# More expert weights converted to bf16 in DRAM ahead of the expert walk, and a new order for routing and opening work

### What does this kernel compute?

```python
for l in range(DEPTH):                       # DEPTH = 2, D_MODEL = 1024
    z = x @ w_in[l] + b_in[l]                # -> u, v, a, g, 512 wide each
    y_a = gelu(u) * (tril(W_s) @ norm(gelu(v)) + b_s)      # chunks of 128 positions
    y_b = silu(groupnorm(causal_conv31(a * sigmoid(g))))   # depthwise
    x = layer_norm(ALPHA * x + concat(y_a, y_b) @ w_out[l] + b_out[l])
    # router: softmax scores; best group of 4 experts by its top-2 sum,
    # then the top-2 experts in it, gates renormalised
    h = silu(x @ w_gate[l, e]) * (x @ w_up[l, e])          # only the two chosen e
    x = layer_norm(ALPHA * x + sum_e gate_e * (h @ w_down[l, e]))
```

### What was edited?

- `STAGED` is experts 4 to 15 of the walk's order, not eight of them: 36 units per layer go through wst, not 24, and the 12 loads that GpSimd issued in the walk (`WALK`) are gone. The conversions are spread over turns 0 to 7 (`CONVERTED`), and up to 8 are in flight (`NST`), not 6.
- SyncE starts loading staged units once the gather of expert 1 has landed (`xi`), not once the token table is there (`tcol_`).
- In the mixer the convolution's first half is issued ahead of parameter work, the routing's matmuls stand behind the transposes (at the tail behind the float32 transposes and logits), and the routing's VectorE part at the tail is moved too. In layer 1 both halves of block 1's convolution are computed in turn 0.
- Parameter work of layer 0 (`params_b`, `pidx_mm`, `rows_of_bias`, one of the convolution matrices) moves from turn -1 to turn 0; two weight loads go behind `mask_spatial`.
- The last tile's output projection writes PSUM banks 3 and 4, not 6 and 7.
- At the end of the mixer two directly loaded units go behind the last scatter of slots. Some semaphores get families of their own per engine.

```diff
--- before.py
+++ after.py
@@ -31,19 +31,18 @@
 SLOT0 = (0, 3)
-STAGED = (4, 5, 7, 8, 10, 11, 13, 14)
+STAGED = tuple(range(4, 16))
 ORDER = tuple((q % 4) * 4 + q // 4 for q in range(16))
...
-SLOTTED = {3: (0,), 5: (1, 2), 8: (3, 4), 9: (5, 6, 7)}
-
-WALK = {1: 18, 2: 19, 3: 20, 4: 27, 5: 28, 6: 29, 7: 36, 8: 37, 9: 38, 10: 45, 11: 46, 12: 47}
-
-CONVERTED = (3, 3, 4, 4, 4, 3, 3)
+SLOTTED = {3: (0,), 5: (1, 2), 8: (3, 4), 9: (5,), 10: (6, 7)}
+
+CONVERTED = (4, 5, 5, 5, 5, 4, 4, 4)
 NX = 10
+NST = 8
@@ -68,7 +67,7 @@
                         ("route", "rx rexp eb cnt gab flag p_route tcol tcol_ p_gate"),
-                        ("final", "flv fmean fin fsum fsq flr"), ("xl", "fl"), ("small_", "out"), ("fill", "gseg"), ("l1", "l2"), ("gv", "vv"), ("sq", "gln gr gth sq"), ("p_u", "p_u p_v"), ("st", "st"), ("lv", "lv2"), ("lr", "lr2")):
+                        ("x32", "p_lg p_x32"), ("ms", "ms0 ms"), ("gn", "gn1 gn"), ("res", "res lv"), ("final", "flv fmean fin fsum fsq flr"), ("xl", "fl"), ("small_", "out"), ("fill", "gseg"), ("l1", "l2"), ("gv", "vv"), ("sq", "gln gr gth sq"), ("p_u", "p_u p_v"), ("st", "st"), ("lv", "lv2"), ("lr", "lr2")):
     for _name in _names.split():
@@ -340,6 +339,9 @@
+        def out_bank(b, j):
+            return 3 if (b, j) == (LAST, 1) else 6
+
         def bc3(a2, k):
@@ -566,8 +568,9 @@
                 y = M.yT[b % 2]
+                bank0 = out_bank(b, j)
                 for half in range(2):
-                    was = claim(6 + half, "res", l, b, j)
+                    was = claim(bank0 + half, "res", l, b, j)
                     if was:
@@ -579,8 +582,8 @@
                     for k in range(8):
-                        pe.matmul(ps[:, 6 + half, :], y[:, k, j * 128:(j + 1) * 128], M.wo[half][:, k, :], start=k == 0, stop=False)
-                    ins = pe.matmul(ps[:, 6 + half, :], onesb[0:65, :], brow[:, 512 + half * 512:1024 + half * 512],
+                        pe.matmul(ps[:, bank0 + half, :], y[:, k, j * 128:(j + 1) * 128], M.wo[half][:, k, :], start=k == 0, stop=False)
+                    ins = pe.matmul(ps[:, bank0 + half, :], onesb[0:65, :], brow[:, 512 + half * 512:1024 + half * 512],
                                     start=False, stop=True)
@@ -631,8 +634,6 @@
                             tr(0, 1, j, t)
-                    if (l, i) == (1, 1):
-                        conv(l, i, 0)
                     if blk(i + 1):
@@ -640,11 +641,14 @@
                             p_proj(l, i + 1, cc)
-                    if l == 0 and i == -1:
+                    if full(l, i) and (l, i) != (1, 1):
+                        conv(l, i, 0)
+                    if (l, i) == (1, 0):
+                        conv(1, 1, 0)
+                        conv(1, 1, 1)
+                    if (l, i) == (0, 0):
                         params_b(0)
                         pidx_mm()
-                    if full(l, i) and (l, i) != (1, 1):
-                        conv(l, i, 0)
                     if full(l, i - 1):
@@ -653,16 +657,16 @@
                         out(l, i - 1, 1)
-                    for g in groups:
-                        if GROUPS[g][-1] + 2 == i:
-                            route(l, g)
                     if full(l, i):
...
                             tr(l, i + 2, j, t)
-                    if full(l, i):
+                    for g in groups:
+                        if GROUPS[g][-1] + 2 == i and i <= LAST:
+                            route(l, g)
+                    if full(l, i) and (l, i) != (1, 1):
                         conv(l, i, 1)
@@ -673,6 +677,9 @@
                         x32(l, i - 1, 1)
+                    for g in groups:
+                        if GROUPS[g][-1] + 2 == i and i > LAST:
+                            route(l, g)
                     if l == 0 and i == -2:
@@ -925,6 +932,8 @@
                         tanh_h(l, i + 1, 3)
+                    if (l, i) == (0, 0):
+                        conv_matrix_2()
                     for g in groups:
@@ -933,9 +942,7 @@
                             gelu_v(l, i, j)
-                    if l == 0 and i == -1:
-                        conv_matrix_2()
-                    elif blk(i + 2):
+                    if blk(i + 2) and (l, i) != (0, -1):
                         for j, _ in tiles_of(i + 2):
@@ -1162,7 +1169,7 @@
                 dve.wait_ge(*at("xc", l, i))
-                stt(xt2, xt2, ALPHA, ps[:, 6:8, :], ALU.mult, ALU.add).then_inc(*on("res", l, b, j))
+                stt(xt2, xt2, ALPHA, ps[:, out_bank(b, j):out_bank(b, j) + 2, :], ALU.mult, ALU.add).then_inc(*on("res", l, b, j))
                 dve.wait_ge(*at("res", l, b, j))
@@ -1413,15 +1420,16 @@
                         h_out(l, i + 1, 3)
-                    if l == 0 and i == -1:
+                    if (l, i) == (0, -1):
                         conv_matrices(0, 1)
+                    if (l, i) == (0, 0):
+                        rows_of_bias(0)
                         params_b(0)
                         pidx_copy()
-                        rows_of_bias(0)
                     if l == 1 and blk(i + 2):
...
                     for g in groups:
-                        if GROUPS[g][-1] + 2 == i:
+                        if GROUPS[g][-1] + 2 == i and i <= LAST:
                             route_b(l, g)
@@ -1444,6 +1452,7 @@
                         if GROUPS[g][-1] + 2 == i and i > LAST:
+                            route_b(l, g)
                             route_c(l, g)
@@ -1602,10 +1611,11 @@
                 u = staged_units[n]
-                if l > 0 or n >= 6:
-                    was = (l, n - 6) if n >= 6 else (0, n + 18)
-                    pool.wait_ge(*at("st", was[0], staged_units[was[1]]))
-                pool.dma_start(out=halves(wst[l][n]), in_=halves(usrc[l][u])).then_inc(*land("st", n % 6, l, u))
+                if n >= NST:
+                    pool.wait_ge(*at("st", l, staged_units[n - NST]))
+                elif l > 0:
+                    pool.wait_ge(*at("st", 0, staged_units[-1 - (len(staged_units) - 1 - n) % NST]))
+                pool.dma_start(out=halves(wst[l][n]), in_=halves(usrc[l][u])).then_inc(*land("st", n % NST, l, u))
@@ -1728,16 +1738,17 @@
                         pool.memset(mixbuf[0].hb[0][:, :, 0:30], 0.0).then_inc(*on("halo0", 0))
-                        pool.wait_ge(*at("small_", 2))
-                        for q in (3, 2, 4, 5):
-                            load_mixer(0, q)
-                        mask_spatial(0)
+                        load_mixer(0, 3)
+                        load_mixer(0, 2)
                     if full(l, i - 1):
...
                     if l == 0 and i == -1:
+                        mask_spatial(0)
+                        load_mixer(0, 4)
+                        load_mixer(0, 5)
                         last_conv_matrix()
@@ -1779,10 +1790,12 @@
                     if i == LAST:
-                        for u in ((5, 6, 7, 8), (4, 5, 6, 7))[l]:
+                        for u in ((5, 6), (4, 5))[l]:
                             load_unit(l, u)
...
                 slot_scatter(l, LAST)
+                for u in ((7, 8), (6, 7))[l]:
+                    load_unit(l, u)
@@ -1823,8 +1836,6 @@
                         mask_spatial(l + 1)
-                    if e in WALK:
-                        load_unit(l, WALK[e])
                     scatter_add(l, e)
@@ -1959,10 +1970,10 @@
                         sp.wait_ge(*at(*ev))
-                sp.dma_start(out=units[s], in_=wst[l][n]).then_inc(*land("staged", n % 12, l, u))
+                sp.dma_start(out=units[s], in_=wst[l][n]).then_inc(*land("staged", n % 15, l, u))
             def experts(l):
-                sp.wait_ge(*at("tcol_", l))
+                sp.wait_ge(*at("xi", l, 1, 2))
                 for u in staged_units:
```

### What did one profiled run look like?

The page is one execution under the profiler, slowest core; times in us unless marked ns, Lnnn a source line. Parts: engine busy times, 40 slices in busy tenths (PEclk is TensorE's granted clock), DMA queues, the critical chain, the costliest instruction groups (busy, mean ns, idle before and its releaser), DMA issues.

```text
span 1822.0 us, 29467 instructions; the slowest of 8 cores (1783.6 to 1822.0 us)
## 1 busy us (share of the span) xinstructions
PE 1325.3 (73%) x9566; PEld 951.9 (52%) x9566; DVE 834.3 (46%) x1985; ACT 582.8 (32%) x916; POOL 639.3 (35%) x760
## 2 busy tenths in 40 slices
PE   2998989989517767788348986999872667669920
PEld 2777767766304544555137764777641445446510
DVE  5454655464522322435245657566463223123337
ACT  3353444434102222232124543454320212123325
POOL 4233224224332533434123332342252333334423
PEclk9899989998658987899669988999885788789965
DMA  9999998942959999999549998775076999999674
GB/s 185 154 128 147 132 143 107 117 96 40 164 117 221 223 217 201 210 207 171 136 105 119 112 131 162 112 116 132 20 128 110 246 213 207 230 233 183 124 215 199
DMA packets 65156, 283.08 MB, mean 155 GB/s; under 512 B 17502, under 2 KB 19030, under 8 KB 49612
## 3 DMA queue, kind: packets, MB, share of 16 engines
q0 software_dynamic: 34560, 164.11, 60.7%
q1 hardware_dynamic: 30156, 116.42, 21.0%
q10 hardware_dynamic: 256, 0.20, 0.1%
HBM read 333.82 MB, written 135.17 MB: 257 GB/s over the span
## 4 chain that ended last, share of the span: by engine, by line
PE 47%; DMA 20%; DVE 14%; issue 11%; ACT 3%; POOL 3%; DVEq 1%; another core or an unknown queue 0%; SPq 0%; POOLq 0%; ACTq 0%
DMA arena<-x1b,tcol 16%; PE ps L536 10%; PE ps L751 5%; PE ps L608 4%; PE ps L582 4%; PE ps L706 4%; PE ps L709 4%; PE ps L486 3%; PE ps L488 3%; DVE arena L1050 3%; DMA x1d<-arena,tcol 2%; DVE rsc L1053 2%; POOL lnr L1581 2%; PE ps L694 2%; PE ps L515 2%
## 5 line engine op out<-in xcount | busy, mean ns | idle before, releaser
L1806 POOL DMA_INDIRECT x1d<-arena,tcol x96 | 153.3, 1597 | 377.4 <-ACT arena L994 231.9
L536 PE MATMUL ps<-arena 128*128 128x256 bf16 (+1 forms) x2108 | 243.3, 278 | 0.0
L536 PEld LDWEIGHTS ps<-arena 128*128 128x128 bf16 x2108 | 206.0, 100 | 31.5
L706 PE MATMUL ps<-arena 128*128 128x384 bf16 (+1 forms) x1024 | 166.1, 307 | 27.2 <-DVE arena L1053 18.1
L1581 POOL TENSOR_TENSOR lnr<-lnmv,mhalf 128x1 f32<-128x1 f32 x66 | 84.1, 1274 | 263.4 <-DVE lnmv L1046 232.8
L1053 DVE TENSOR_TENSOR arena<-arena,ps 128x384 bf16<-128x384 f32 x128 | 70.6, 553 | 215.7 <-PE ps L709 197.6
L709 PE MATMUL ps<-arena 128*128 128x384 bf16 (+1 forms) x1024 | 164.9, 305 | 1.8 <-issue 1.8
L694 PE MATMUL ps<-identb,arena 128*128 128x128 bf16 x768 | 63.1, 245 | 139.4 <-DMA arena<-x1b,tcol 138.9
L582 PE MATMUL ps<-arena 128*128 128x512 bf16 x528 | 134.1, 399 | 21.6 <-DVE arena L1050 21.5
L983 ACT ACTIVATE arena<-ps 128x384 f32<-128x384 f32 x128 | 62.9, 491 | 241.6 <-PE ps L706 223.9
L706 PEld LDWEIGHTS ps<-arena 128*128 128x128 bf16 x1024 | 100.9, 100 | 73.3 <-issue 32.8
(11 more groups left out here) (185 smaller groups left out, 2189.6 us busy)
## 6 DMA issues: line engine op xcount, KB each, us to landing
arena<-wst SPq DMA_DIRECT2D x48, 1024.0 KB, 19.9
x1d<-arena SPq DMA_DIRECT2D x33, 512.0 KB, 18.4
arena<-x1d SPq DMA_DIRECT2D x33, 512.0 KB, 9.1
wst<-w_gate POOLq DMA_DIRECT2D x16, 1024.0 KB, 21.4
wst<-w_up POOLq DMA_DIRECT2D x16, 1024.0 KB, 24.9
wst<-w_down POOLq DMA_DIRECT2D x16, 1024.0 KB, 34.1
arena<-w_gate POOLq DMA_DIRECT2D x16, 1024.0 KB
arena<-w_up POOLq DMA_DIRECT2D x16, 1024.0 KB, 29.7
```

Source lines behind the costliest of these rows:

```text
L536: ins = pe.matmul(ps[:, bank, q * 256:q * 256 + n], M.Dk[cc][:, k, :], M.hb[b % 2][:, cc, k:k + n], start=k == 0, stop=k == CW - 1)
L706: ins = pe.matmul(ps[:, pg, 0:n], Wg[:, k, fc * 128:(fc + 1) * 128], xg[:, k, 0:n], start=k == 0, stop=k == 7)
L1806: pool.indirect_dma_start(out=x1d, out_offset=bass.IndirectOffsetOnAxis(ap=tcol[:, q:q + 1], axis=0), in_=yo_b[n % NYO], in_offset=None, b ...
```

### What were the times without the change?

| | |
|---|---|
| time, median of 3 runs | 1815.14 us (1811.19 to 1890.39) |
| profiled execution, its own time | 1823.51 us |
| profiled execution, span of the slowest core (core 3) | 1822.0 us |
| spans of the 8 cores | 1783.6 to 1822.0 us |
| PE / PEld busy | 1325.3 us (73%) / 951.9 us (52%) |
| DVE / ACT / POOL busy | 834.3 / 582.8 / 639.3 us |
| DMA | 283.08 MB, mean 155 GB/s |
| mean granted TensorE clock, core 3 | 0.840 of full speed |

### Faster or slower?

New time over old: 1.0638, so slower.

The changed kernel takes 1924.83 us (median of 4 runs, 1916.4 to 1941.66), the kernel before in the same comparison 1813.16 us: ratio 1.0638, 95% interval 1.0591 to 1.0684. It is 6.4% slower.

A forecast was written before the change was run, and what follows sets the result against it. The prediction took the walk as bound by DMA and the mixer by PE. Walks -55 us, mixers +10 and opening, routing order and banks -3 summed to -48 us: 1767 us, 8 times in 10 between 1728 and 1812 us.

The forecast's parts named there:

- so they fit: Mixer: 12 more conversions per layer, at least 85 us of DMA, fit in about 65 us free late plus the tails.
- The price of a conversion: Mixer: a 1.05 MB unit costs 7.1 us on the software queue, at 6.7 us per MB.
- The later loads of x: Mixer: later x loads and weight loads, charged together with the added conversions at 5 us per layer.
- The walk: Both walks: 12 units move from 7.1 to 3.4 us each, 44 us less DMA per walk, 55 us of time saved.
- The first walk: Walk of layer 0: 30 us of the 44 us less DMA shows as time, since dependent waits of PE remain.
- The rival named: Mixer: five conversions a turn outrun the queue, GpSimd waits some 6 us in 16 turns, about 1880 us; slower, chance 0.10.
- The opening, the routing order, the banks: Opening, routing order and spare PSUM banks together give back perhaps 3 us.

### Why was the prediction wrong?

The prediction was 1767 us (1728 to 1812) and faster; 1924.83 us was measured.

**The main cause.** The 12 further conversions a layer (a weight unit each, float32 to bf16, DRAM to DRAM, on GpSimd's DMA queue) are more than the turns of the mixer leave to the DMA engines. While they queue, the mixer's own loads and stores land late, and the mixer stands. With 12 conversions a layer left out and everything else of the change in place, the mixers fell from 601.9 and 566.8 us to 533.7 and 522.0 us and the kernel to 0.989 of before; with the staging put back it ran at 1.002, and with the staging alone on the kernel before at 1.050. That a backlog is enough, without one byte more, was shown by pressing the 24 conversions of the kernel before into five turns: mixers 73.5 and 51.7 us longer, beside stretches with the engines at 0.09. There, from 135 to 270 us, both queues moved 701 packets, of 20 KB for the conversions and 3 KB for the mixer's transfers, and a 512 KB store of the mixer took 106.2 us to land; with no conversions beside it, it took 2.7 us. (That run also allowed 8 conversions in flight, not 6. So did the run with 12 left out, whose mixers were short, but at three or four a turn; with five a turn the limit was not varied alone.) How much of the changed kernel's delay is the crowding of single turns and how much the larger sum was not separated: its 36 conversions spread as four in each of nine turns gave mixers of 588.4 and 580.7 us, no cure.

**The failed step: "so they fit".** The prediction compared at least 85 us of further DMA time with about 65 us free in one late stretch and some at each tail, and charged 5 us a layer. The measured charge was 75.6 and 50.3 us. Three things were wrong in it.

- The free time was in the wrong place. It came after the conversions. The sum over the stage did not ask whether one turn's conversions end within the turn. In the kernel before, from 90 to 360 us, the conversions' queue moved 22.56 MB in 79.0% of the time and the mixer's queue 11.67 MB in 15.4%:

```profile
q0 software_dynamic: 1344, 22.56, 79.0%
q1 hardware_dynamic: 3854, 11.67, 15.4%
```

  That is 9.45 and 3.56 us per MB (of a conversion only the bf16 bytes written are counted, not the float32 bytes read). A unit of 1.05 MB is 9.9 us; the six transfers of a turn (two tiles, each loaded, stored in float32 and stored in bf16: 2.62 MB) are 9.3 us. As a turn took about 47.5 us (the first conversions of turns 1 and 6 were issued at 92.18 and 329.62 us), 3.4 conversions a turn need 43 us, four 49 us and five 59 us, as an estimate. The kernel before averages 3.4; the change 4.5.

```profile
92.18 0.63 POOL L1608 DMA_DIRECT2D wst<-w_gate  x1 [0.22 <-issue]
...
329.62 0.63 POOL L1608 DMA_DIRECT2D wst<-w_gate  x1 [0.29 <-issue]
```

  At this price the sum over the stage was tight too: with 119 us for 12 conversions the DMA time of the mixers before, 429 and 378 us, comes to 548 us in a mixer of 530 us and 497 us in one of 525 us. That asks for 18 us in layer 0 and nothing in layer 1, where the mixers grew by 75.6 and 50.3 us; the larger part is the waiting.
- The price of a conversion was too low, 7.1 us for a measured 9.9 us. The mean of the software queue was taken over gathers, scatter-adds and direct loads as well. The trace of before could show this: from 180 to 270 us, in the mixer, it reads 136 GB/s at a DMA share of 0.97, and from 540 to 630 us, in the walk, 222 GB/s at 1.00.
- The later loads of x were put at almost nothing, 5 us a layer with everything else. The mixer's transfers need only 9.3 us of a turn, yet among queued conversions, from 100 to 210 us, a load of x took 87.9 us and a store of x1 94.6 us to land in the changed kernel (medians of 2 and 3). So GpSimd, after issuing five conversions at 193 us, came to the next batch at 288 us, two turns' time for one:

```profile
193.18 0.59 POOL L1618 DMA_DIRECT2D wst<-w_down  x1 [0.29 <-issue]
...
287.93 0.62 POOL L1618 DMA_DIRECT2D wst<-w_up  x1 [0.28 <-issue]
```

**The walk.** Here the mechanism held. The prediction had 44 us less DMA time in each walk; the slowest cores show about 48 us less. PE's waits for gathered rows fell with it, from 138.9 to 77.5 us over both walks:

```profile
PE ps L694 <- DMA arena<-x1b,tcol: 138.9, 29, 16.2
```

```profile
PE ps L701 <- DMA arena<-x1b,tcol: 77.5, 32, 7.7
```

The prediction turned the DMA time into 30 and 25 us of time; measured were 18.8 and 23.9 us, 42.7 for 55. The first walk is the mis-sized term. Its DMA share is down from 0.94 to 0.84 and PE still idles 69 us of it (90 before), so DMA no longer limits all of it; what else does was not tested. With 12 conversions left out, so that the mixers were not delayed, the walks gave 10.8 and 24.2 us, and the kernel was 1.1% faster than before, not the 3% forecast.

**The rival named.** The strongest way to slower that the prediction named was that five a turn outrun the queue. That was right, but it was priced by GpSimd's waits on earlier conversions (16 turns of 6 us, 1880 us in all) and given too little weight, a chance of 0.10. Those waits are 29.6 us; the mixer stood instead on ACT and DVE, whose waits for loads of x, loads of x1d and stores of x1b rose from 39.1 to 160.3 us on the slowest cores.

**The opening, the routing order, the banks.** Forecast was a gain of 3 us; the part of the change without the staging measured 1.0017 (0.9981 to 1.0052), no gain that can be seen.

Left open: why the full change costs 1.3 points more than its staging alone; whether 36 conversions can be placed in the mixer at all without delaying it; and how much of the delay would go if the mixer's transfers did not take turns with larger packets, since the one try at smaller packets left them as large.

### What carries over to other kernels?

Work moved off a DMA-bound stage must fit the stage that receives it turn by turn, not only in its sum: divide the receiving stage's DMA time by its turns, and add what each turn must move anyway. Price a transfer from a stretch that holds its kind alone; the mean of a queue hides factors. And a transfer that nobody waits for is not harmless beside one that somebody waits for: if its queue never runs empty, a small urgent store can take about forty times as long (106.2 us for 2.7 us).

### What was not expected of the hardware?

- Two DMA queues that both had work moved equal numbers of packets, 701 and 701 in 135 us, at 94.4% and 5.3% of the engines' time.
- A conversion from DRAM to DRAM used 9.45 us of the engines per MB written, where plain transfers of the mixer used 3.56.
- Cutting a conversion's rows from 2048 to 512 elements left its packets at 21 to 22 KB.
